# Moving the modulation products of a two-block transformer kernel between the stages of VectorE's program

### What is the reference?

```
mod_l = split((silu(c)     @ ada_w[l] + ada_b[l]), 6)     # latent tokens
mod_c = split((silu(c_ctx) @ ada_w[l] + ada_b[l]), 6)     # context tokens
h     = rms_norm(x, g) * (1 + mod[1]) + mod[0]
x     = x + mod[2] * (mixer(h) @ w_out[l])
h     = rms_norm(x, g') * (1 + mod[4]) + mod[3]
x     = x + mod[5] * conv_ffn(h)                          # up, 3-tap conv, silu gate, down
```

### What does the change do?

The ada tiles 36 to 79 are taken in the up stage of layer 0, two ahead of the convolution of each even tile (22 x 2). `wout` keeps 32 to 35 (two ahead of b = 0 and of b = 4), the down stage and the odd heads have none. The order of the tiles in the ring changes with it, the bias is added in groups of 8 (and of 4 at the ends), and two waits take the marks of the new groups.

```diff
     def wout_tiles(layer):
         for b in range(KD):
-            if layer == 0 and b in (0, 2, 4):
-                ada_tiles(32 + b, 33 + b)
+            if layer == 0 and b % 4 == 0:
+                ada_tiles(32 + b // 2, 33 + b // 2)
             tile(("wout", layer, b), f"wout{layer}", b, "product", "wout", layer, b)
...
             tile(("up", layer, j), f"up{layer}", j, "rest_pool" if layer == 0 else "rest", "up", layer, j)
+            if layer == 0 and j % 2:
+                ada_tiles(35 + j, 36 + j)
         for j in range(FB):
             tile(("down", layer, j), f"down{layer}", j, "rest", "down", layer, j)
-            if layer == 0:
-                ada_tiles(38 + j)
...
     for i in range(4):
-        tile(("odd", i, 0), "odd", 4 * i, "product", "odd", i, 0)
-        ada_tiles(60 + 5 * i, 61 + 5 * i, 62 + 5 * i)
-        tile(("odd", i, 1), "odd", 4 * i + 1, "product", "odd", i, 1)
-        tile(("odd", i, 2), "odd", 4 * i + 2, "product", "odd", i, 2)
-        ada_tiles(63 + 5 * i, 64 + 5 * i)
-        tile(("odd", i, 3), "odd", 4 * i + 3, "product", "odd", i, 3)
+        for s in range(4):
+            tile(("odd", i, s), "odd", 4 * i + s, "product", "odd", i, s)
...
-    def dve_ada(j0, n=2):
+    def dve_ada(j0):
...
-        for j in range(j0, j0 + n):
+        for j in (j0, j0 + 1):
...
         for b in range(KD):
-            if layer == 0 and b in (0, 2, 4):
-                dve_ada(32 + b)
+            if layer == 0 and b % 4 == 0:
+                dve_ada(32 + b // 2)
             if layer == 0 and b == 5:
-                dve_ada_bias(32, 6)
+                dve_ada_bias(32, 4)
...
-        gains(layer, 1, segs, at("mod_added", 24 if layer == 0 else 60))
+        gains(layer, 1, segs, at("mod_added", 24 if layer == 0 else 76))
...
             cv = V_CONV + (layer * FB + fb) * 8 + 4 * g
+            if layer == 0 and g == 0:
+                dve_ada(36 + j)
+                if j % 8 == 6:
+                    dve_ada_bias(30 + j, 8)
+                elif j == 2 * FB - 2:
+                    dve_ada_bias(76, 4)
...
-            if layer == 0:
-                dve_ada(38 + j, 1)
-        if layer == 0:
-            dve_ada_bias(38, FB)
...
-        dve_ada(60 + 5 * i, 3)
         dve_norm(("odd", i, 0), BANK[6], SEQ, gq1[:, 0:1], q1, u1)
-        dve_ada(63 + 5 * i)
-        if i == 3:
-            dve_ada_bias(60, 20)
         dve_rope(("odd", i), ROPE1, BANK[5], u3)
...
-        dve_modulate(1, at("mod_added", 38))
+        dve_modulate(1, at("mod_added", 44))
```

### What did one profiled run look like?

The page is one execution under the profiler, slowest core; times in us unless marked ns, Lnnn a source line. Parts: engine busy times, 40 slices in busy tenths (PEclk is TensorE's granted clock), DMA queues, the critical chain, the costliest instruction groups (busy, mean ns, idle before and its releaser), DMA issues.

```text
span 1804.1 us, 24330 instructions
## 1 busy us (share of the span) xinstructions
PE 1656.2 (92%) x9336; PEld 1324.4 (73%) x9336; DVE 982.6 (54%) x2015; ACT 653.0 (36%) x1247; POOL 473.4 (26%) x394
## 2 busy tenths in 40 slices
PE   7999998989999899899898998969999999987788
PEld 5555555458888788666567998969888898786676
DVE  4478888542222387557763886554554453227721
ACT  2442242143333322223333555434444442125401
POOL 1011110035555400032210110036555553013201
PEclk9999999999999999999999999989999999998899
DMA  9234323422332265343333555543343343252231
GB/s 349 105 117 142 114 90 111 136 77 102 101 98 94 70 219 190 105 134 128 120 116 129 180 183 164 183 135 129 118 139 119 129 139 97 80 191 71 71 105 58
DMA packets 63954, 231.69 MB, mean 128 GB/s; under 512 B 7408, under 2 KB 8432, under 8 KB 63584
## 3 DMA queue, kind: packets, MB, share of 16 engines
q1 hardware_dynamic: 61376, 220.75, 36.3%
q0 software_dynamic: 1744, 4.72, 0.9%
q10 hardware_dynamic: 720, 4.68, 0.6%
HBM read 229.08 MB, written 1.05 MB: 128 GB/s over the span
## 4 chain that ended last, share of the span: by engine, by line
PE 84%; DVE 9%; ACT 3%; issue 2%; DMA 1%; POOL 1%; DVEq 0%; SPq 0%; ACTq 0%; POOLq 0%
PE ps L222 17%; PE ps L240 11%; PE ps L242 10%; PE ps L241 10%; PE ps L1183 3%; PE ps L1184 3%; PE ps L1185 3%; PE ps L1606 3%; PE ps L714 3%; PE ps L230 3%; PE ps L704 2%; PE ps L607 2%; PE ps L284 2%; PE ps L369 1%; PE ps L1430 1%
## 5 line engine op out<-in xcount | busy, mean ns | idle before, releaser
L249 ACT ACTIVATE weights_rounded<-ring 128x1024 fp32r<-128x1024 f32 x196 | 204.9, 1053 | 106.6 <-PE ps L1185 106.6
L240 PE MATMUL ps<-h_hi,weights_rounded 128*128 128x512 f32 (+1 forms) x656 | 222.0, 338 | 5.0 <-POOL weights_rest L261 2.9
L242 PE MATMUL ps<-h_hi,weights_rest 128*128 128x512 f32 (+1 forms) x656 | 221.6, 338 | 0.0
L241 PE MATMUL ps<-h_lo,weights_rounded 128*128 128x512 f32 (+1 forms) x656 | 221.6, 338 | 0.0
L255 DVE TENSOR_TENSOR weights_rest<-ring,weights_rounded 128x1024 fp32r<-128x1024 f32 x130 | 167.7, 1294 | 70.5 <-ACT weights_rounded L249 70.5
L222 PE MATMUL ps<-h,ring 128*128 128x512 f32 (+1 forms) x496 | 199.0, 558 | 7.1 <-DVE h L460 7.1
L261 POOL TENSOR_TENSOR weights_rest<-ring,weights_rounded 128x1024 fp32r<-128x1024 f32 x66 | 158.6, 2405 | 158.5 <-ACT weights_rounded L249 158.5
L222 PEld LDWEIGHTS ps<-h,ring 128*128 128x128 f32 x496 | 96.1, 196 | 101.2 <-issue 93.4
L1154 DVE SCALAR_TENSOR_TENSOR scratch<-ps,vectors,scratch 128x510 f32<-128x510 f32 (+1 forms) x88 | 54.1, 615 | 194.8 <-ACT scratch L1114 194.8
L222 PE MATMUL ps<-mix,ring 128*128 128x256 f32 (+1 forms) x512 | 144.6, 446 | 13.4 <-DVE mix L957 4.7
L222 PEld LDWEIGHTS ps<-mix,ring 128*128 128x128 f32 x512 | 100.6, 197 | 56.6 <-issue 31.0
(11 more groups left out here) (247 smaller groups left out, 3451.8 us busy)
## 6 DMA issues: line engine op xcount, KB each, us to landing
ring<-in_up SPq DMA_DIRECT2D x88, 512.0 KB, 3.5
ring<-in_ada_rest SPq DMA_DIRECT2D x80, 512.0 KB, 3.5
ring<-in_a_in SPq DMA_DIRECT2D x80, 512.0 KB, 3.5
ring<-in_down SPq DMA_DIRECT2D x44, 512.0 KB, 3.5
ring<-in_even SPq DMA_DIRECT2D x20, 512.0 KB, 3.6
ring<-in_ada_first SPq DMA_DIRECT2D x16, 512.0 KB, 8.5
ring<-in_wout SPq DMA_DIRECT2D x16, 512.0 KB, 3.5
ring<-in_odd SPq DMA_DIRECT2D x16, 512.0 KB, 4.8
```

Of the source, the lines that this page charges most:

```text
L240: te.matmul(bank[:, 0:n], wh[:, k, :], hi(k), start=k == 0, stop=False)
L241: te.matmul(bank[:, 0:n], wh[:, k, :], lo(k), start=False, stop=False)
L242: ins = te.matmul(bank[:, 0:n], wl[:, k, :], hi(k), start=False, stop=k == KD - 1)
L249: sc.activation(pair[0], place(*key), ACT.Copy).then_inc(*mark("rounded", *key))
```

### How fast was the old version?

| | |
|---|---|
| median of 3 runs | 1805.48 us (1804.28 to 1810.4) |
| the profiled execution | 1805.48 us, its span 1804.1 us |
| mean granted clock of TensorE | 0.963 |
| TensorE busy | 1656.2 us, 92% |
| VectorE / ScalarE / GpSimd busy | 982.6 / 653.0 / 473.4 us |
| read from HBM | 229.08 MB, 128 GB/s over the span |

### What was expected?

TensorE, full in the up and down stages, bounds the kernel before; afterwards VectorE's 12.98 us cycle bounds the up stage. 1805.48 + 42.6 = 1848 us (78%: 1838 to 1858), 8-in-10 range 1830 to 1865.

### Faster or slower?

New time over old: 1.0249, so slower.

| | before | after |
|---|---|---|
| median | 1807.7 us (4 runs, 1804.28 to 1810.4) | 1852.97 us (4 runs, 1852.1 to 1853.34) |
| ratio to before | | 1.0249, 95% interval 1.0232 to 1.0266 |
| the profiled execution, its span | 1805.48, 1804.1 us | 1848.8, 1847.4 us |
| VectorE / GpSimd busy | 982.6 / 473.4 us | 1083.8 / 527.6 us |

A few executions of some kernels take far longer than the others of the same kernel (3130.7 us for the profiled one of e2_spread); all ratios leave them out.

The account below looks back on a forecast made before the run.

Parts of the forecast that it names:

- Old places give back nothing: Output projection, down stage and odd heads: removing their ada tiles gains 0; the heads could give at most 4.2 us.
- Counting says it fits: Up stage, per two tiles: VectorE's 7.74 us and GpSimd's 6.09 us each fit in TensorE's 10.88 us.
- Two-operand ada products and GpSimd's reads take turns: Up stage: one chain, one holder at a time; ada instruction holds 1.08 us, rest 2.26, hidden product 1.15.
- The cycle: Steady up stage, per two tiles: the chain of turns plus convolutions takes 12.98 us against TensorE's 10.88.
- The end: End of the up stage: the silu starts at about 668.84 instead of 626.25, so +42.6 us.
- After the stage nothing changes: Down stage, heads and all behind: as long as before, merely moved by 42.6 us; down cannot win it back.
- Ring, queue: Up-stage loads through the ring and SP's queue: 162 GB/s, tightest tile has 7 us of cover, price 0.
- whole durations: Rival, up stage: turns block for whole recorded durations, without the 0.14 us slack; 17 us more, 1865 us; chance 5%.
- no change: Rival, up stage: VectorE keeps its turn or rests fall beside convolutions, cycle under 10.88 us; 1805 us; chance 7%.
- half: Rival, up stage: one rest slips beside the convolutions in every second cycle; +21 us, 1827 us; chance 6%.
- The clock: Rival, up stage: TensorE's clock falls in its idle gaps; brief falls cost nothing, staying low 190 us more; chance 2%.
- Faster by the old places: Rival: the chain does not bind and the heads lose 4.2 us of rope waits; 1801 us; over 0.3% faster: 2%.

Follow-up runs that it names:

- e2_spread: Kernel after the change with one ada tile ahead of each tile's convolution instead of two ahead of each even one; ratio to before 1.0104, +19 us.
- e8: Kernel after the change with the up stage's rests and hidden products on VectorE instead of GpSimd; ratio to before 1.0006, +1 us.
- e1: Kernel after the change with one-operand maximum reductions replacing the up stage's two-operand ada products, loads kept; ratio to before 0.9997, -0.5 us.
- e6: Kernel after the change with zero fills of about equal length replacing GpSimd's rests for up tiles 3 to 43; ratio to before 1.0009, +2 us.
- e5: Kernel after the change with up-stage ada products over 8 of 1024 columns, loads and waits kept; ratio to before 1.0011, +2 us.
- b_again: The kernel before the change, unchanged, run and traced a second time; ratio to before 0.9998, 0 us.
- e4: Kernel after the change without ada tiles 36 to 79, neither loads nor products anywhere; ratio to before 0.9991, -1.6 us.

### Why was the prediction right?

- *Old places give back nothing*: right. The down stage is full in both; leaving the work out altogether wins 0 to 3 us. The 4.2 us named as the most that the heads could give rest on an incomplete reading: in a head of before TensorE also waits 0.66, 1.38 and 0.45 us for other work of VectorE. None of these shrank either (0.65, 1.37 and 0.46 in the first head of after).
- *Counting says it fits*: right as counting (e8 does all of it on one engine), and not what decides.
- *Two-operand ada products and GpSimd's reads take turns*: shown by e1 (one operand), e6 (writes) and e5. The handover of 0.14 us before the recorded end is there too (the three handovers it was read from are 0.14, 0.14 and 0.16, so they agree to 0.02 and not to 0.01): the ada instructions were to take 2.2 to 3.4 us, and from the second on they take 2.19, 3.37 and 3.29. By whole recorded durations the cycle would have been 13.82 us, and 12.88 was measured. The trace agrees with the "fully blocks" of the Trainium skill (SBUF — State Buffer, Who interferes with whom) in who waits for whom.
- *The cycle*: 12.98 forecast, 12.87 to 12.94 measured without a bias addition (12.90 on average) and 13.1 with one. Twenty cycles from 401.40 to 660.59 are 259.2 us; 260.6 with the bias was forecast.
- *The end*: +42.6 forecast at the silu, 41.9 measured, of which 0.9 was there before the stage began (the rest of 399.33 against 398.45). So the stage costs 41.0 us, and the sum was 1.6 too high: 0.08 in each of 20 cycles, of which 0.05 in the four convolution instructions (2.87 us from 528.14 to 531.01, not 2.92). The bias additions cost the 0.20 that was put for them.
- *After the stage nothing changes*: right to within 1.4 us, by which the spans differ more than the starts of the down stage, but not step by step. Behind the odd heads the kernel after is 46.0 us late (992.28 against 946.27), 3.6 of it lost in the heads at the lower clock; in the second block, which is the same program in both, it wins 2.7 back in these two executions.
- *Size*: +45.3 us between the medians (interval 42 to 48) against 42.6. The forecast of 1848 us had 1848.8 in the profiled execution and 1853 in the median. That median also stands beside a before-median of 1807.7 where the forecast started from 1805.48. The profiled execution of after is 3 us under its six others (1851.8 to 1853.3), none of which has a trace, so the mechanism is measured for 41 to 42 us, and what the 3 to 4 us beyond that are stays open.
- *Ring, queue*: put at 0. e1, with the same loads, has -0.5 us (-2.4 to 1.1), and e5 has 0.4 to 3.8. TensorE is full in e5's up stage, so its 2 us lie elsewhere; its heads take 2.0 us more than those of b_again.

Of the rivals, whole durations, no change and half are excluded by cycles of 12.87 to 13.1 us. The clock did fall behind two of the gaps, for some 3 us each, and as the prediction had said of such a fall it had no price; that it would stay low is excluded by the 0.98 of the whole stage. Faster by the old places is excluded by e4.

### What carries over to other kernels?

Before moving work into an engine's idle time, ask for each instruction of the two engines that share a way to SBUF whether they may overlap at all: here VectorE's two-operand work and GpSimd's reading work have to be added up as if they were one engine, and that sum, plus what depends on it in series, is set against the bound. In this stage 7.74 us of VectorE and 6.09 us of GpSimd each fit in 10.88 us, and together they took 12.9. One blocked pair of instructions in a quiet corner of the trace gives the price of each turn, and it multiplies.

### What did the runs show of the hardware?

The port passes from one engine to the other instruction by instruction, even between two instructions that follow each other within 0.05 us on one engine; I expected that from three handovers, and it held in every cycle looked at. What I had not expected is how exactly the busy time hides it: an 8-column instruction of some 0.15 us reads as 2.32 us of work. And the lower clock level in the odd heads comes and goes between executions of the same program (39.5 or 41.1 us from the first head's rope wait to the second's, in the two traces of before), so a difference of 1.6 us in one head of one trace says nothing.
